# Output projection, routing, experts and final norm in one block; final rows sorted by group; two experts' weights in halves of the mixed tokens

## What was changed

The three last stages become one block. The raw rows of `x1` are stored and gathered in place of the normalized ones; the norm's factor is carried in the table entry and applied inside the expert. Each result is weighted by twice its weight and the gathered row is added, so that a token's two `y2` rows sum to twice the final row (the norm takes 4 times the epsilon). `y2` is filled once in an earlier stage. The tokens are also sorted by group; six blocks of 112 rows are gathered, normalized and scattered to the output during expert tiles 6 to 23, three blocks of 128 after the last tile. The third and fourth expert's gate-up weights each lie over one half of the columns of the mixed tokens (strided by row), and their first loads start after tile 4 and tile 8 of the projection.

```diff
-            if len(e.sems) > 100:
+            if len(e.sems) > 100 or stage is stage_mix:
...
@@ stage_rwkv_front, SyncE
                 sp.dma_start(w[:, n % 2], a["w_in"][...]).then_inc(w_loaded[n % 2], 16)
+                if n < 3 + NTT:
+                    sp.dma_start(e.y2_d.rearrange("(u p x) (h d) -> u p (x h) d", p=P, x=2, h=2)[n - 3],
+                                 e.const[:, 0:512].unsqueeze(1).to_broadcast([P, 4, 512])).then_inc(y2_filled, 16)
...
@@ stage_out_and_route, stage_moe, stage_final -> stage_experts
+HALF_ROWS = FIN_ROWS // 2
+FINALS = tuple((HALF_ROWS * i, HALF_ROWS) for i in range(2 * (GR - 1))) + tuple(
+    (at, P) for at in range(FIN_ROWS * (GR - 1), NT, P))
+N_EARLY = 2 * (GR - 1)
+PER_GROUP = EPG * R // P
-    e.wgu_late = e.late[:, 0:NL * KD * 2 * DE].rearrange("p (u k n) -> p u k n", u=NL, k=KD)
+        wgu_late = [e.mixedT[:, :, u * 2 * DE:(u + 1) * 2 * DE] for u in range(NL)]
...
             for t in range(NTT):
-                if t == NTT - 1:
-                    sp.wait_ge(made, NTT)
-                    for u in range(NL):
-                        sp.dma_start(e.wgu_late[:, u], a["we_gu"][EARLY + u]).then_inc(e.gu_loaded[EARLY + u], 16)
-                sp.wait_ge(h_ready, t + 1)
-                sp.dma_start(e.h_d[t * P:(t + 1) * P, :], hx[:, t % 2]).then_inc(h_stored[t % 2], 16)
+                sp.wait_ge(added, t + 1)
+                sp.dma_start(e.x1_d[t * P:(t + 1) * P, :], e.x1[:, t]).then_inc(x1_stored, 16)
+                for u in range(NL):
+                    if t * P == (u + 1) * 2 * DE:
+                        sp.dma_start(wgu_late[u], a["we_gu"][EARLY + u]).then_inc(gu_loaded[EARLY + u], 16)
...
@@ GpSimd, over the expert tiles
             for t in range(TILES):
-                if t + NW < TILES:
-                    pool.wait_ge(turned, t + 1)
-                    gather(pool, hx[:, t % NW], ent[:, t + NW, 0:1], gathered[t % NW])
-                pool.wait_ge(y_act, t + 1)
-                pool.wait_ge(y_dve, t + 1)
-                scatter(pool, y[:, t % NW], ent[:, t, 1:2], scattered[t % NW])
+                g, at = divmod(t, PER_GROUP)
+                if at == PER_GROUP - 1 and g:
+                    store(2 * g - 2)
+                    store(2 * g - 1)
+                pool.wait_ge(y_ready, t + 1)
+                scatter_rows(pool, y[:, t % NW], ent[:, t, 1:2], scattered[t % NW])
+                if t + NW < TILES:
+                    gather_rows(pool, x[:, t % NW], ent[:, t + NW, 0:1], gathered[t % NW])
+                if at == 0 and g:
+                    results_in(t)
+                    load(2 * g - 2)
+                    load(2 * g - 1)
+            results_in(TILES)
...
+            for i in range(N_EARLY, len(FINALS)):
+                load(i)
+            for i in range(N_EARLY, len(FINALS)):
+                store(i)
...
@@ ScalarE, over the expert tiles
-                act_e.activation(y[:, t % NW, 0:512], yp[:, 0], ACT.Copy, scale=weight(t)).then_inc(y_act, 1)
-                act_e.activation(act_g[:, t % 2], gu[t % 2][:, 0:DE], ACT.Silu).then_inc(silu, 1)
+                act_e.activation(act_g[:, t % 2], gu[t % 2][:, 0:DE], ACT.Silu, scale=scale(t)).then_inc(silu, 1)
+                g, at = divmod(t, PER_GROUP)
+                if at == PER_GROUP - 2 and g:
+                    for i in (2 * g - 2, 2 * g - 1):
+                        deviation(i, i % NFB, f_sum, f_sq, f_std, i)
...
@@ VectorE, over the expert tiles
-                dve.tensor_scalar(y[:, t % NW, 512:D], yp[:, 1], weight(t), None, ALU.mult).then_inc(y_dve, 1)
+                result_rows(dve, P, t % NW, weight(t), y_ready)     # y = yp * weight + x, 128x1024
...
+                if at == PER_GROUP - 2 and g:
+                    total_of(2 * g - 2)
+                    total_of(2 * g - 1)
+                if at == PER_GROUP - 1 and g:
+                    for i in (2 * g - 2, 2 * g - 1):
+                        finish(i, i % NFB, f_std, f_rstd, f_out, i)
```

More of the change, by code:

```diff
@@ L1766, in stage_mix @@
     e.rw_mem.close()
-    e.count = e.sb("count", [1, NE + 1], I32)
+    e.count = e.sb("count", [1, 1], I32)
     e.mix_mem = e.ctx.enter_context(ExitStack())
@@ L2139, in stage_out_and_route, with stage_experts @@
+N_EARLY = 2 * (GR - 1)
+PER_GROUP = EPG * R // P
+def stage_experts(e):
     nc, a, sem = e.nc, e.a, e.sem
     st = e.steps["dve"]
+    NW, NG, TILES, NFB = 4, NE // 4, NE * R // P, 4
+    NL = NW - EARLY
+    BATCHES = ((0, 4), (4, 7), (7, NTT))
+    size = lambda t: P if t else NS
+    half = KD // 2
     x_loaded = [sem(f"xr_loaded{b}") for b in range(3)]
     made, added, sq, std, rstd = sem("wo_made"), sem("x1_added"), sem("x1_sq"), sem("x1_std"), sem("x1_rstd")
-    h_ready, h_stored, h_turned, hT_ready, logits_made, logits_kept = (
-        sem("h_ready"), [sem(f"h_stored{b}") for b in range(2)], sem("h_turned"), sem("hT_ready"), sem("logits_made"), sem("logits_kept"))
+    x1_stored, h_turned, hT_ready, logits_made, logits_kept = (sem("x1_stored"), sem("h_turned"), sem("hT_ready"),
+                                                              sem("logits_made"), sem("logits_kept"))
@@ L2157, in stage_out_and_route @@
-    e.moe_ent = e.moe_w.enter_context(nc.sbuf_tensor("moe_ent", [P, NE * R // P, 4], I32))
-    x_zero = sem("moe_x_zero")
-    BATCHES = ((0, 4), (4, 7), (7, NTT))
-    with memory(e) as (sb, ps), nc.Block() as block:
+    ent_loaded = [sem(f"ent_loaded{b}") for b in range(4)]
+    gu_loaded, wd_loaded = ([sem(f"{n}_loaded{b}") for b in range(NW)] for n in ("gu", "wd"))
+    gathered, scattered = ([sem(f"moe_{n}{b}") for b in range(NW)] for n in ("gathered", "scattered"))
+    turned, hT_act, hT_dve = (sem(f"moe_{n}") for n in ("turned", "hT_act", "hT_dve"))
@@ new lines, in stage_experts @@
+    made_gu, silu, acted, a_turned, aT_ready = (sem(f"moe_{n}") for n in ("made_gu", "silu", "acted", "a_turned", "aT_ready"))
+    made_y, y_ready = sem("moe_made_y"), sem("moe_y_ready")
+    count_set, order_ready, ordered, fent_loaded, gain_loaded = (sem("count_set"), sem("order_ready"), sem("ordered"),
+                                                                 sem("fent_loaded"), sem("gain_loaded"))
+    f_loaded, f_stored = ([sem(f"f_{n}{b}") for b in range(NFB)] for n in ("loaded", "stored"))
@@ new lines, in stage_experts @@
+    f_sum, f_sq, f_std, f_rstd, f_out = (sem(f"f_{n}") for n in ("sum", "sq", "std", "rstd", "out"))
+    again = {n: sem(f"again_{n}") for n in "loaded sum sq std rstd out stored".split()}
+    more = {n: sem(f"more_{n}") for n in ("ent gathered loaded turned hT_act hT_dve made_gu silu acted a_turned aT_ready "
+                                          "made_y y_ready scattered go").split()}
+    with memory(e) as (sb, ps), nc.Block() as block:
+        wgu_early, wd_early = sb("wgu", [P, EARLY, KD, 2 * DE]), sb("wd", [P, EARLY, 2, D])
+        wgu_late = [e.mixedT[:, :, u * 2 * DE:(u + 1) * 2 * DE] for u in range(NL)]
+        over_wo = e.wo.rearrange("p k n -> p (k n)")
+        wd_late = over_wo[:, 0:NL * 2 * D].rearrange("p (u k n) -> p u k n", u=NL, k=2)
+        wgu = [wgu_early[:, u] for u in range(EARLY)] + wgu_late
+        wd = [wd_early[:, u] for u in range(EARLY)] + [wd_late[:, u] for u in range(NL)]
+        x = over_wo[:, NL * 2 * D:(NL * 2 + NW) * D].rearrange("p (u n) -> p u n", u=NW)
+        ent = sb("moe_ent", [P, TILES, 4], I32)
@@ new lines, in stage_experts @@
+        act_g, act = (e.beside_x1[:, 2 * D + b * 2 * DE:2 * D + (b + 1) * 2 * DE].rearrange("p (d n) -> p d n", d=2)
+                      for b in range(2))
+        over_x1 = e.x1.rearrange("p t d -> p (t d)")
+        fy = over_x1[:, 0:NFB * 2 * D].rearrange("p (b j d) -> p b j d", b=NFB, j=2)
+        gain = over_x1[:, NFB * 2 * D:(NFB * 2 + 1) * D]
+        aT = sb("moe_aT", [P, 2, 2, P])
+        more_ent = sb("moe_more_ent", [R, 4], I32)
+        fent = sb("final_ent", [P, len(FINALS), 4], I32)
@@ L2170, in stage_out_and_route @@
         gd, eq, ohg, bias4 = n9("gd", GR), n9("eq", GR), n9("ohg", GR), n9("bias4", GR)
-        el, cand, o1, o2, both, tmp = (n9(x) for x in "el cand o1 o2 both tmp".split())
+        el, cand, o1, o2, both, tmp = (n9(n) for n in "el cand o1 o2 both tmp".split())
         prev = sb("r_prev", [P, NTT + 1, NE])
@@ L2180, in stage_out_and_route, with after @@
         lp = ps("lg_p", [P, 512])
         rp = ps("rank_p", [P, 512])
+        turned_p = hp[:].rearrange("p c (k n) -> p (c k) n", n=P)
+        yp, gu, ap = xp[0], [xp[1][:, b] for b in range(2)], lp
+        weight = lambda t: ent[:, t, 2:3].bitcast(F32)
+        scale = lambda t: ent[:, t, 3:4].bitcast(F32)
+        more_weight, more_scale = more_ent[:, 2:3].bitcast(F32), more_ent[:, 3:4].bitcast(F32)
+        def after(eng, s_, v):
+            if v > 0:
+                eng.wait_ge(s_, v)
@@ new lines, in turn_tokens, with gate_up, turn_act @@
+        def turn_tokens(pe, src, n, done):
+            for k in range(KD):
```

(255 more changed lines are left out.)

442 lines of the change are left out of this document (92 added, 350 removed).

## The computation

```python
x = x + mixed                                   # mixed = (gated branches) @ w_o
x = x + hier_moe(rmsnorm(x, norm_ffn), w_grp, w_exp, we_gate, we_up, we_down)
y = rmsnorm(x, norm_final)

def hier_moe(...):
    # the best of 4 groups per token, then the best 2 of its 8 experts
    weights = jax.nn.softmax(top_v, axis=-1) * p_grp
    ...
        yb = (jax.nn.silu(xb @ we_gate[e]) * (xb @ we_up[e])) @ we_down[e]
        return yb * w_b[:, None].astype(yb.dtype)
...
def rmsnorm(x, g):
    y = x * lax.rsqrt(jnp.mean(x * x, axis=-1, keepdims=True) + NORM_EPS)
    return y * g
```

## The kernel as it stood

| | |
|---|---|
| time, median of 3 runs | 1708.64 us (1707.14 to 1710.31) |
| profiled execution, its own time | 1701.73 us |
| span of the profiled execution | 1700.0 us |
| TensorE busy | 1546.7 us, 91% of the span |
| VectorE, ScalarE, GpSimd busy | 613.0, 376.9, 314.4 us |
| DMA moved | 299.50 MB, mean 176 GB/s |
| granted TensorE clock, mean | 0.961 |

### Its profile

The page is one execution under the profiler, slowest core; times in us unless marked ns, Lnnn a source line. Parts: engine busy times, 40 slices in busy tenths (PEclk is TensorE's granted clock), DMA queues, the critical chain, the costliest instruction groups (busy, mean ns, idle before and its releaser), DMA issues. The chain is left out here.

```text
span 1700.0 us, 29331 instructions
## 1 busy us (share of the span) xinstructions
PE 1546.7 (91%) x12215; PEld 903.5 (53%) x12215; DVE 613.0 (36%) x1306; ACT 376.9 (22%) x733; POOL 314.4 (18%) x383
## 2 busy tenths in 40 slices
PE   7999998989999999899979998999998499999950
PEld 4664464555878888567657764444554133333310
DVE  4203144432265547415523232442245111111117
ACT  3002154443233322122211111121111111111103
POOL 3001155652200000242233200000001211111101
PEclk9999999999999999999989998999999699999985
DMA  6603399998201012341232208226203499999927
GB/s 224 235 22 112 126 338 338 369 321 313 59 26 37 25 37 58 102 127 49 71 57 58 59 26 328 86 75 242 92 37 127 148 353 396 397 395 405 397 87 289
DMA packets 98164, 299.50 MB, mean 176 GB/s; under 512 B 27736, under 2 KB 38168, under 8 KB 87504
## 3 DMA queue, kind: packets, MB, share of 16 engines
q1 hardware_dynamic: 72144, 231.74, 37.0%
q0 software_dynamic: 24592, 61.59, 11.0%
q10 hardware_dynamic: 1296, 4.29, 0.7%
HBM read 258.74 MB, written 46.68 MB: 180 GB/s over the span
## 5 line engine op out<-in xcount | busy, mean ns | idle before, releaser
L1168 PE MATMUL rw_pp<-rows,rw_w 128*128 128x264 f32 x960 | 217.8, 387 | 0.0
L1481 PE MATMUL gate_p<-rows,gate_w 128*128 128x352 f32 x672 | 207.6, 465 | 0.2 <-DMA gate_w<-in_w_in 0.2
L1168 PEld LDWEIGHTS rw_pp<-rows,rw_w 128*128 128x128 f32 x960 | 181.6, 190 | 33.4 <-issue 2.8
L1481 PEld LDWEIGHTS gate_p<-rows,gate_w 128*128 128x128 f32 x672 | 126.1, 191 | 72.6 <-ACT u_rw L1631 5.2
L2528 PE MATMUL moe_gu<-wgu,rows 128*32 128x512 f32 (+1 forms) x640 | 124.3, 613 | 1.8 <-ACT rows L2546 1.2
L2528 PE MATMUL moe_gu<-late,rows 128*32 128x512 f32 (+1 forms) x640 | 122.6, 599 | 0.0
L2214 PE MATMUL x_p<-late 128*128 128x512 f32 x256 | 113.1, 595 | 0.0
L1446 POOL DMA_DIRECT2D t_ring<-t_blocks x128 | 69.3, 549 | 141.5 <-DVE tt L1700 135.3
L453 POOL DMA_INDIRECT rows<-in_cache_kT,page_index x41 | 41.7, 1018 | 191.7 <-PE fox_b L509 102.4
L2214 PEld LDWEIGHTS x_p<-late 128*128 128x128 f32 x256 | 47.4, 190 | 55.2 <-issue 55.2
L928 DVE CUSTOM_DVE_ANT_0 fox_work<-fox_a,fox_work 128x1024 f32<-128x1024 f32 (+7 forms) x64 | 47.0, 754 | 67.9 <-PE fox_a L609 49.9
(11 more groups left out here) (427 smaller groups left out, 2352.5 us busy)
## 6 DMA issues: line engine op xcount, KB each, us to landing
wgu<-in_we_gu SPq DMA_DIRECT2D x16, 2048.0 KB, 13.1
late<-in_we_gu SPq DMA_DIRECT2D x16, 2048.0 KB, 12.4
wd<-in_we_down SPq DMA_DIRECT2D x16, 1024.0 KB, 9.3
late<-in_we_down SPq DMA_DIRECT2D x16, 1024.0 KB, 12.7
rows<-in_cache_kT SPq DMA_DIRECT2D x41, 256.0 KB, 5.0
gate_rows<-u_rw SPq DMA_DIRECT2D x54, 176.0 KB, 1.9
rows<-in_cache_v SPq DMA_DIRECT2D x34, 256.0 KB, 7.7
mix_gate<-gate_rows SPq DMA_DIRECT2D x16, 528.0 KB, 3.9
```

The source lines that it names most:

```text
L1168: mm = pe.matmul(pp[u % 2][:, c, 0:QN], w[:, n % 2, k, :] if n else e.w_first[:, k, :], e.xnT[:, k, at:at + QN], start=(i == 0), stop=(i = ...
L1481: mm = pe.matmul(out[:, 0:GATE_N], gw[:, j % 2, k, :], e.xnT[:, k, at], start=(k == 0), stop=(k == KD - 1))
```

## Measured

Run time went up by 1.1%.

The changed kernel took 1725.4 us (median, 1721.3 to 1726.9, 10 runs) against 1705.9 us before (1699.7 to 1710.3, 10 runs): a ratio of 1.0113, 95% interval 1.0098 to 1.0127. The change costs 19 us where a saving of 13 was forecast. The profiled spans are 1722.1 us after and 1700.0 before, 22.1 us apart, and the two traces divide that difference into three parts.

What follows compares the result with a forecast made beforehand. The prediction took the experts as bound by TensorE, with the DMA just behind. Tail -30, hand-over -3, DMA waits +17 and engine work, zero fill and semaphores +3 gave -13 us: 1695 us, range 1677 to 1708.

Steps and rivals of the forecast that it cites:

- the limit: Expert stage: bound by TensorE, with the DMA just behind it, its share slices at 9 for most of the stage.
- a shorter tail: After the last result rows: 56 us for nine tiles becomes 26 us, as six of nine blocks finish earlier; 30 us saved.
- a hand-over without the barrier: From second gather of tokens to TensorE's start: 5.8 us behind a barrier becomes the 3 us counted without it; 3 us saved.
- a longer expert stage: Expert stage: 17 us added as TensorE waits for DMA, and 3 us for other work in front of TensorE's operands.
- its way to the slower side: Expert stage turns DMA-bound, all 34 us show, with 8 us of stalls behind VectorE: 1717 us; slower had chance 0.08.
- half of the added DMA work would hide: Expert stage: of 34 us of added DMA work, half, 17 us, was taken as TensorE waits.
- 2 KB rows: Late gate-up weights: rows shrink from 16 to 2 KB, 12,544 more packets at about 1 ns each, 13 us of DMA.
- 21 us for the early blocks: Expert stage: the six early blocks gather and scatter 8.3 MB, claimed to take 21 us of DMA.
- The 3 us for engine work, zero fill and semaphores: VectorE and ScalarE work before TensorE's operands, zero fill of y2, one more clearing of semaphores: 3 us added.
- 26 us of tail: After the experts: last-tile scaling 1, scatter landing 3, branch 1, three gathers 10, arithmetic 6, scatter and end 5 us.

## Afterwards

### Why the prediction was wrong

The forecast was 1695 us (1677 to 1708), and the kernel took 1725.4 against 1705.9 before. Below, the expert stage runs from the first transposition for the experts to the issue of the last scatter of their results, and the tail from there to the end.

**The main cause.** The change moves six of nine final blocks (rows of the result to be gathered, normalized and stored), with 8.3 MB of DMA, from the tail into the expert stage, and there the DMA is already full and feeds TensorE just in time. The experts' weights then come late. With these gathers and scatters left out, and all their arithmetic kept, the kernel took 1687.8 us instead of 1725.4, and the expert stage 312.6 us instead of 350.5: 38 of the 47 us by which the change lengthened it (303.1 us before).

**What was right.** The prediction named the limit: TensorE at its peak with the DMA just behind it. Before the change the DMA was 0.97 to 1.02 busy from 1380 to 1600 us, at 377 to 417 GB/s. It also had the signs of the parts right: a shorter tail, a hand-over without the barrier (3 us said, 3.7 measured), and a longer expert stage; and its way to the slower side, a stage bound by DMA with stalls behind VectorE, was the one that happened. That way was priced at 1717 us: 34 us of DMA and 8 us of stalls behind VectorE. The stage grew by 47.4 us, of which the added wait behind VectorE's copy is 3.0.

**The step that failed: half of the added DMA work would hide.** The prediction counted 34 us of added DMA work (21 for the early blocks, 13 for the 2 KB rows) and took 17 us of it as waits, with nothing in the rows to say that there was room for the other half. There was none: the packets of the two queues took 49.4 us more in the stage (19.3 and 30.1), and the stage was 47.4 us longer. Weight loads of 2 MB landed in 12.4 and 12.5 us (medians) before and in 16.4 and 20.6 after, and a tile of the experts takes 12.3 us, so a buffer freed one tile ahead is no longer filled in time. The load behind the longest wait shows it:

```profile
1613.21 0.33 SPq L2346 DMA_DIRECT2D wgu<-in_we_gu  x1
```

It was issued 12.4 us before TensorE came for it (1625.56 us) and landed 20.8 us after its issue, beside two early gathers issued at 1613.19 and 1614.49 us. TensorE's waits for gate-up weights went from 0.6 to 31.0 us.

**The 21 us for the early blocks were too few, for a reason that is not in their bytes.** The software queue's time in the stage is 21.3% of 350.5 us with the blocks' traffic and 14.3% of 312.6 us without it: 75 and 45 us, 30 us for 8.3 MB, or 277 GB/s instead of the 400 that the 21 us stood for. Before the change this queue moved its 16.3 MB in the stage at 366 GB/s. And the weights on the other queue took 239 us instead of 229 for the same 88.6 MB. The dip can be seen where the first two blocks are gathered, in the DMA view of the changed kernel from 1440 to 1465 us (queues: packets, MB, share; issues: count, KB each, us to landing):

```profile
GB/s 361 288 269 367 347 459 433 413 367 275 301 321 288 249 354 229 269 236 243 210 164 151 157 203 269 249 301 236 262 256 242 282 256 226 302 279 377 354 344 383
...
q1 hardware_dynamic: 631, 4.02, 54.0%
q0 software_dynamic: 752, 3.17, 45.9%
...
late<-in_we_gu SPq DMA_DIRECT2D x2, 2048.0 KB, 27.5
...
rows<-y,final_ent POOLq DMA_INDIRECT x2, 24.4
```

Both queues are slow at once: 4.02 MB in 13.5 us is 298 GB/s, 3.17 MB in 11.5 us is 276. It is not the gather as a form: plain loads of the same size and row length in its place left the kernel at 1723.4 us. Nor are the 2 KB rows needed for it: with the weights contiguous three slices of the stage still fall to 245, 240 and 256 GB/s. And the gather is less slow by itself: in the tail, where the last three have the DMA to themselves, 3.15 MB took 53.3% of 16 us, 369 GB/s. What in the mixture costs the rate stays open.

**A term was missing: the clock.** In the longest wait TensorE's granted clock falls from 1.00 to 0.50, the lower of its two levels (1.2 instead of 2.4 GHz), and the first matmuls after it run there. The windows view of the changed kernel has the 25.5 us before that wait, the wait, the first matmuls behind it and some ten microseconds later (length in us, PE busy with instructions, granted clock, DMA share, GB/s):

```profile
1600.00:1625.50 25.50, 25.50 (x172) 1.00 1.03 402
1625.60:1634.00 8.40, 0.00 (x0) 0.75 0.99 229
1634.10:1637.60 3.50, 3.50 (x16) 0.50 1.01 289
...
1644.30:1646.00 1.70, 1.70 (x20) 1.00 1.05 392
```

And the timeline of the same matmuls:

```profile
1634.05 3.64 PE L2276 MATMUL x_p<-wgu,rows 128*32 128x512 f32 x16 [8.49 <-DMA wgu<-in_we_gu]
...
1644.28 1.89 PE L2276 MATMUL x_p<-wgu,rows 128*32 128x512 f32 x16
```

Sixteen matmuls of this form take 3.64 us after the wait and 1.89 us ten microseconds later. Behind waits of 2.69 and 3.06 us the first sixteen took 3.28 and 3.45 us. Over the stage the clock is 0.94 of full speed instead of 0.99 and the matmuls are busy 311.3 us instead of 298.2. The Trainium skill (TensorE: Matmul & The Clock Gate, Part 1: The HAM clock gate) describes the gate as having two settings and a TensorE that idles as falling to the half rate; the trace agrees. Waits and clock together account for the stage: 31.0 - 0.6 us for weights, 3.5 - 0.5 behind VectorE's copy, 13.1 of slower matmuls make 46.5 of the 47.4 us. Of the 38 us of the early blocks' traffic, 28 are waits and 10 the clock.

**The 2 KB rows were priced somewhat too high, and they are not the cause.** The forecast was 13 us of DMA in the stage for 12,544 more packets. With the weights contiguous again (12,775 packets fewer in the stage) the hardware queue was busy 231.9 us there instead of 239.4 and the software queue 72.1 instead of 74.7: 10 us together. The expert stage was 10.5 us shorter and the kernel 6 us faster (1719.5 us). The rest went to the part before the experts, which began 6 us later in that kernel's trace; the delay is there before the projection, where nothing was edited, and why is open. With the early blocks' traffic gone, the same rows cost 2.6 us of the stage: they hurt where the DMA is already behind. The Trainium skill (DMA: Bandwidth & Descriptors, Specifications) puts the smallest transfer for line rate at 512 B; here rows of 2 KB cost the hardware queue about 12 us over the whole run (37.8% of 1722.1 us against 37.2% of 1718.1, with 14,336 packets more), and the measurement decides. Loading the third expert's gate-up weights sooner gained nothing: before, both late loads were issued 36 us ahead of the first expert matmul.

**The 3 us for engine work, zero fill and semaphores were too few.** With contiguous weights and no traffic for the early blocks, the stage was still 310.0 us, 7 more than before the change: 3.8 us of added waits behind VectorE's copy and 2.5 us of slower matmuls. VectorE scales two early blocks in front of the copy that TensorE's down product needs; in the last tile this costs a wait of 2.7 us, and the 32 matmuls behind it take 6.29 us instead of 3.64. The zero fill shows no cost: the front stage's 960 matmuls span 425.9 to 677.9 us after and 427.4 to 679.3 before, 252 us both times.

**The tail was mis-sized: 30 us saved were forecast, 21.6 measured.** The forecast left 26 us of tail: 5 up to the first gather of the end, 16 from there to the last scaling, 5 for the last scatter and the end. Measured were 34.9: 5.1, 16.9 and 13.0, of which 1.2 to the last issued scatter and 11.8 from that issue to the end of the span. So only the last term failed. The last DMA packet moves some 3.5 us after the issue; what the remaining 8 us are, the profile does not show, and it stays open. All five traces with the merged stages have 10.8 to 11.8 us from the last issue to the end. Before, the last store was issued 4.0 us ahead of the end of the span.

### What to carry to other kernels

Work moved under a stage is free only if that stage has room in everything the work needs. Where the DMA share of the stage is full and loads land just inside the time of a tile, count every moved byte as time, and add what each wait costs in TensorE clock. Here bytes worth 21 us at the stage's usual rate became 38 us, more than the tail gave back. Look also at what small work stands in front of the operand that the busiest engine needs next.

### What the runs showed that was not expected

- At a DMA share of 1.0 the rate is not fixed: it was 377 to 417 GB/s over stretches of 20 to 40 us with weights and token gathers alone, and mostly 200 to 300 GB/s for 13 to 18 us at each of the three pairs of early gathers; at the first pair both queues were slow.
- A wait of 8.5 us for weights cost another 1.75 us in the first 16 matmuls behind it (3.64 instead of 1.89 us), and over the stage the early blocks' traffic cost 10 us of slower matmuls beside 28 us of waits.
- Rows of 2 KB instead of 16 KB cost the hardware queue 12 us over the run for 14,336 more packets, 0.8 ns each, and 8 us with the early blocks' traffic gone; in the stage they cost 10.5 us with that traffic and 2.6 without.
